# Attention keys normed span by span in the projections, value features last, and the norm's tiles in a new order

## What was changed

The norm takes the last tile first, loads tile by tile in a ring of six, and three fills (two of qi, the first span of small) run within it, between the transposes of two tiles. The rel products stand between the spans of the first feature. Features come as k, ka, v, va. The key norm (square, sum by the `halves_sum` matmul, logarithm, exponential, product) moves from the branches into the projections, three sums for each feature of keys, and ka is stored normed. Loads of weights, grow and U are issued in another order. In the branches the sums are gone, the value transposes 2 and 3 come after the band, and SyncE issues loads by use.

```diff
+TILE_ORDER = [NT - 1] + list(range(NT - 1))
+X_RING, EARLY_FILLS = 6, 3
+
+
+def ready_at(a, b):
+
+    return max(j for j, t in enumerate(TILE_ORDER) if tile_col(t) < b and tile_col(t) + tile_rows(t) > a) + 1
...
-        for t, (lo, hi) in enumerate(parts):
-            n = tile_rows(lo)
-            src = x_hist[tile_col(lo):tile_col(lo) + n * (hi - lo)].rearrange("(t p) d -> p t d", p=n)
-            sp.dma_start(xt[:n, lo:hi], src).then_inc(x_loaded[t], 16)
-            if t == 0:
-                sp.dma_start(consts[:], const_tab).then_inc(consts_in, 16)
-            if t == 1:
-                with nc.allow_non_contiguous_dma(reason="norm_w by partition"):
-                    sp.dma_start(nwT[:], norm_w.rearrange("l (k p) -> p (l k)", p=P)).then_inc(nw_loaded, 16)
-            if t == len(parts) - 2:
-                weights.load_feature(sp, 0)
+        def load(j):
+            n, c = rows_of(j), tile_col(TILE_ORDER[j])
+            if j >= X_RING:
+                sp.wait_ge(scaled, j - X_RING + 1)
+            sp.dma_start(xt[:n, j % X_RING], x_hist[c:c + n]).then_inc(x_loaded[j], 16)
+
+        load(0)
+        sp.dma_start(consts[:], const_tab).then_inc(consts_in, 16)
+        load(1)
+        with nc.allow_non_contiguous_dma(reason="norm_w by partition"):
+            sp.dma_start(nwT[:], norm_w.rearrange("l (k p) -> p (l k)", p=P)).then_inc(nw_loaded, 16)
+        load(2)
         weights.load_own(sp, 0)
+        load(3)
+        weights.load_feature(sp, 0)
+        for j in range(4, NT - 1):
+            load(j)
+        weights.load_own(sp, 1)
+        load(NT - 1)
         weights.load_feature(sp, 1)
-        weights.load_own(sp, 1)
         weights.load_feature(sp, 2)
...
+            if t == 5:
+                early_fills.scalar(act, 0)
+                early_fills.scalar(act, 1)
+            if t == 8:
+                early_fills.scalar(act, 2)
...
+            if t in (2, 3, 6):
+                early_fills.tensor(pe, {2: 0, 3: 1, 6: 2}[t])
...
-    BANKS, STAGES, Y = 8, 3, 3
+    BANKS, FIRST_BANK, STAGES, Y = 8, 4, 3, 3
     BY_DVE = ("decay", "kk")
-    BY_DRAM = ("ka", "va", "za", "zb", "ga", "gb")
+    BY_DRAM = ("va", "za", "zb", "ga", "gb")
 
     def __init__(self):
 
         self.features = [("k", f, OFF_KB + P * f) for f in range(H)]
-        self.features += [("va", f, OFF_VA + P * f) for f in range(KA)]
-        self.features += [("v", f, OFF_VB + P * f) for f in range(H)] + [("ka", f, OFF_KA + P * f) for f in range(KA)]
+        self.features += [("ka", f, OFF_KA + P * f) for f in range(KA)]
+        self.features += [("v", f, OFF_VB + P * f) for f in range(H)] + [("va", f, OFF_VA + P * f) for f in range(KA)]
 
         own = lambda what, off, w: [(what, n, off + 2 * P * n) for n in range(w // (2 * P))]
         self.own = own("qi", OFF_QI, WA) + own("qa", OFF_QA, WA) + own("qb", OFF_QB, D) + own("za", OFF_ZA, WA)
         self.own += own("zb", OFF_ZB, D) + own("ga", OFF_GA, D) + own("gb", OFF_GB, D)
         self.slots = len(self.features)
-        fills = [("small", s) for s in range(len(spans(T)))]
-        fills += [("qi", f) for f in range(4)] + [("small_turned",)]
-        fills += [("rel", h, s) for h in range(H) for s in range(len(spans(T)))] + [("decay",)]
+        fills = [("qi", 0), ("qi", 1), ("small", 0), ("small", 1), ("qi", 2), ("qi", 3), ("small", 2), ("small_turned",)]
+        rel = [("rel", h, s) for h in range(H) for s in range(len(spans(T)))]
         self.own_of = {}
         at = 2
         for n, (what, f, _) in enumerate(self.features):
-            fills += [(what, f, s) for s in range(len(spans(T)))]
+            for i in range(len(spans(T))):
+                fills += [(what, f, i)] + (rel[H * i:H * i + H] if n == 0 else [])
+                if what == "ka" and i:
+                    fills += [("ksum", f, i - 1)]
+                if H < n <= H + KA and i == 0:
+                    fills += [("ksum", n - H - 1, len(spans(T)) - 1)]
+            if n == 0:
+                fills += [("decay",)]
...
+        def save_keys(f):
+            sp.wait_ge(k_scaled, f + 1)
+            sp.dma_start(dram["ka"][f], key_home[f]).then_inc(saves.ka[f], 16)
...
+        load_feature(3)
+        load_own(2)
+        load_own(3)
         read(sp, ("small", last_span))
         sp.dma_start(kiT[DH:P], kiT[0:DH]).then_inc(ki_twice, 16)
-        o = 2
+        o = 4
         for n in range(plan.slots):
-            upto = 2 + -(-(len(plan.own) - 2) * (n + 1) // plan.slots)
-            if n + 3 <= plan.slots:
+            upto = max(o, 2 + -(-(len(plan.own) - 2) * (n + 1) // plan.slots))
+            if n and n + 3 <= plan.slots:
                 load_feature(n + 3)
             for o in range(o, upto):
                 load_own(o)
             o = upto
             if n == plan.slots - 2:
                 early_loads(sp)
-            if n == 0:
+            if n == 1:
                 sp.wait_ge(grow_saved, 16 * NT)
-                for h in range(E):
-                    load_grow(h)
+                load_grow(0)
+                load_grow(1)
+            if 2 <= n < E:
+                load_grow(n)
             if E <= n - 1 < H:
                 load_grow(n - 1)
+            if H + 2 < n <= H + 2 + KA:
+                save_keys(n - H - 3)
...
+        if what == "small":
+            tiles = ready_at(*spans(T)[key[1]])
+            pe.wait_ge(normed.high, 2 * tiles)
+            pe.wait_ge(normed.low, tiles)
+            pe.wait_ge(normed.low_by_dve, tiles)
+        if what == "qi":
+            pe.wait_ge(normed.own, 2)
+            if n + plan.FIRST_BANK >= plan.BANKS:
+                pe.wait_ge(normed.weighted, 2 * NT)
...
+        elif what == "ksum":
+            f, (a, b) = key[1], spans(T)[key[2]]
+            pe.wait_ge(k_squares, len(spans(T)) * f + key[2] + 1)
+            last = nc.tensor.matmul(out[:, 0:b - a], halves_sum, key_norm[f][:, a:b], start=True, stop=True)
...
+        if what == "ka":
+            f, (a, b) = key[1], spans(T)[key[2]]
+            if a == 0:
+                free_keys(act, f)
+            act.wait_ge(filled, no[key] + 1)
+            nc.scalar.activation(key_norm[f][:, a:b], src[:, 0:b - a], ACT.Square).then_inc(k_squares, 1)
+            nc.scalar.activation(key_home[f][:, a:b], src[:, 0:b - a], ACT.Copy).then_inc(read_act, 1)
+            return
+        if what == "ksum":
+            f, (a, b) = key[1], spans(T)[key[2]]
+            act.wait_ge(filled, no[key] + 1)
+            nc.scalar.activation(key_norm[f][:, a:b], src[:, 0:b - a], ACT.Ln, scale=1.0 / DH,
+                                 bias=eps[:, 0:1]).then_inc(read_act, 1)
+            if key[2] == last_span:
+                read(act, key)
+                nc.scalar.activation(key_norm[f], key_norm[f], ACT.Exp, scale=-0.5).then_inc(k_rooted, 1)
...
+            if 4 <= slot < H + 4 and key[2] == last_span - 1:
+                save_u(slot - 4)
...
+        def norm_keys(f):
+
+            if f == 0:
+                dve.wait_ge(kw_loaded, 32)
+            dve.wait_ge(k_rooted, f + 1)
+            nc.vector.scalar_tensor_tensor(key_home[f], key_home[f], space.kw[:, 0:1], key_norm[f], ALU.mult,
+                                           ALU.mult).then_inc(k_scaled, 1)
...
-    S = range(len(spans(T)))
-    head = [[("row",), ("q_norm",)]] + [[("vtr", f, g)] for f in range(KA) for g in range(3)]
-    head += [[("qT",)]] + [[("ksq", f)] + [("ksum", f, s) for s in S] for f in range(KA)]
-    head += [[("kexp", f) for f in range(KA)], [("knorm", f) for f in range(KA)]] + [[("band", c)] for c in range(4)]
+    values = lambda f: [[("vtr", f, g)] for g in range(3)]
+    head = [[("row",), ("q_norm",)]] + values(0) + values(1) + [[("qT",)]] + [[("band", c)] for c in range(4)]
+    head += values(2) + values(3)
...
         saves.wait_y(sp)
+        for f in range(KA):
+            sp.wait_ge(saves.ka[f], 16)
         load_tokens(sp, 0)
-        load_values(sp, 0)
-        load_values(sp, 1)
         sp.wait_ge(saves.step, HIDE_STEPS)
         sp.dma_start(bias_sb[:], rel_bias).then_inc(tables_loaded, 16)
         sp.dma_start(table_sb[:], table).then_inc(tables_loaded, 16)
         load_tokens(sp, 1)
         with nc.allow_non_contiguous_dma(reason="one weight per partition"):
             sp.dma_start(gw[:], gdn_norm_w.rearrange("l d -> d l")).then_inc(gw_loaded, 16)
-            for j, w in enumerate((q_norm_w, k_norm_w)):
-                for half in range(2):
-                    sp.dma_start(nw[DH * half:DH * half + DH, j:j + 1],
-                                 w.rearrange("l d -> d l")).then_inc(nw_loaded, 16)
...
+        load_values(sp, 0)
         load_inverse(0)
+        load_values(sp, 1)
         load_inverse(1)
         load_keys()
-        load_values(sp, 2)
-        load_values(sp, 3)
         read(sp, ("row",))
         sp.dma_start(dram["band"], row_sb[:]).then_inc(row_saved, 16)
         sp.wait_ge(row_saved, 16)
-        wait_filled(sp, ("vtr", KA - 1, 2))
```

(204 more changed lines are left out.)

177 lines of the change are left out of this document (66 added, 111 removed).

## The computation

```python
h = rms_norm(x, norm_w)
p = h @ w_in      # split: qa, ka, va, za | qi, ki, wi | qb, kb, vb, zb, bb, ab | ga, gb
# branch a: 8 heads of 64; the indexer's scores keep the 256 best causal keys of each query
q, k = rms_norm(qa, q_norm_w), rms_norm(ka, k_norm_w)          # per head
score = sum_h wi[h] * relu(qi[h] @ ki.T)
ya = (softmax(q @ k_sel.T / 8 + t5_bias) @ v_sel * silu(za)) @ w_proj_a
# branch b: gated delta rule, 8 heads of 128
qg, kg, vg = silu(causal_conv4(concat(qb, kb, vb)))
ob = gated_delta_rule(l2(qg), l2(kg), vg, g(ab), sigmoid(bb))
yb = (rms_norm(ob, gdn_norm_w) * silu(zb)) @ w_proj_b
out = x + (sigmoid(ga) * ya + sigmoid(gb) * yb) @ w_out
```

## Where the time went without the edit

| what | value |
|---|---|
| median time (2 runs) | 684.21 us (683.27 to 685.15) |
| the profiled execution's own time | 683.99 us |
| its span (slowest core, core 0) | 682.4 us |
| spans of the other cores | 662.8 to 678.1 us |
| TensorE busy | 612.2 us, 90% |
| VectorE / ScalarE / GpSimd busy | 450.4 / 303.1 / 143.9 us |
| mean granted TensorE clock, core 0 | 0.967 |
| 0 to 47 us: TensorE busy, DMA share | 19.63 us, 0.81 |
| 92 to 125 us: TensorE busy, DMA share | 28.60 of 33 us, 0.94 |
| 125 to 420 us: TensorE busy | 289.24 of 295 us |
| 460 to 475 us: TensorE busy, granted clock | 4.77 of 15 us, 0.60 |
| 475 to 510 us: TensorE busy, granted clock | 30.31 of 35 us, 0.88 |
| 510 to 640 us: TensorE busy | 122.70 of 130 us |

### Its profile

The page is one execution under the profiler, slowest core; times in us unless marked ns, Lnnn a source line. Parts: engine busy times, 40 slices in busy tenths (PEclk is TensorE's granted clock), DMA queues, the critical chain, the costliest instruction groups (busy, mean ns, idle before and its releaser), DMA issues.

```text
span 682.4 us, 11214 instructions; the slowest of 8 cores (662.8 to 682.4 us)
## 1 busy us (share of the span) xinstructions
PE 612.2 (90%) x4469; PEld 553.2 (81%) x4469; DVE 450.4 (66%) x710; ACT 303.1 (44%) x631; POOL 143.9 (21%) x103
## 2 busy tenths in 40 slices
PE   2569897999997999999999999984888899999888
PEld 1459796999996999999999999983766788888643
DVE  2940755378684659999999999915448765756510
ACT  5633722456675465212344123231673766463500
POOL 0341033333222121231233233401002100000000
PEclk9999898999997999999999999995988989999999
DMA  8954069455655565389444433686563440394920
GB/s 213 236 59 94 15 151 243 133 169 161 166 146 171 180 188 171 106 148 278 135 134 136 149 115 135 195 247 203 114 151 101 101 102 23 86 292 157 325 80 31
DMA packets 138854, 103.03 MB, mean 151 GB/s; under 512 B 38316, under 2 KB 127260, under 8 KB 138732
## 3 DMA queue, kind: packets, MB, share of 16 engines
q1 hardware_dynamic: 121540, 82.04, 45.2%
q10 hardware_dynamic: 17264, 20.29, 8.4%
HBM read 80.04 MB, written 22.00 MB: 150 GB/s over the span
## 4 chain that ended last, share of the span: by engine, by line
PE 70%; DMA 9%; issue 7%; ACT 7%; DVE 4%; POOL 3%; SPq 1%; ACTq 0%; DVEq 0%; POOLq 0%
PE bank L97 14%; PE bank L88 11%; PE bank L89 11%; PE bank L90 11%; DMA U_dram<-early_free 3%; PE bank L1257 3%; DMA own_raw<-in_w_in 3%; PE bank L1306 2%; PE bank L1221 2%; PE bank L649 2%; PE bank L1286 2%; PE bank L1299 2%; DMA xt<-in_x_hist 2%; PE bank L1385 2%; PE bank L1363 1%
## 5 line engine op out<-in xcount | busy, mean ns | idle before, releaser
L88 PE MATMUL bank<-h_high,w_high 128*128 128x352 f32 (+3 forms) x600 | 197.7, 330 | 4.9 <-DVE h_low L232 4.9
L89 PE MATMUL bank<-h_low,w_high 128*128 128x352 f32 (+3 forms) x600 | 193.7, 323 | 0.0
L90 PE MATMUL bank<-h_high,w_low 128*128 128x352 f32 (+3 forms) x600 | 193.3, 322 | 0.0
L88 PEld LDWEIGHTS bank<-h_high,w_high 128*128 128x128 f32 (+1 forms) x600 | 112.9, 188 | 5.9 <-ACT h_high L215 5.3
L89 PEld LDWEIGHTS bank<-h_low,w_high 128*128 128x128 f32 (+1 forms) x600 | 112.7, 188 | 0.7
L90 PEld LDWEIGHTS bank<-h_high,w_low 128*128 128x128 f32 (+1 forms) x600 | 112.7, 188 | 0.3
L857 DVE SCALAR_TENSOR_TENSOR early_free<-early_free,cw 128x1040 f32<-128x1040 f32 x48 | 85.7, 1784 | 27.3 <-ACT early_free L736 26.2
L552 POOL CAST w_high<-w_raw 128x1024 fp32r<-128x1024 f32 x24 | 29.6, 1233 | 246.6 <-PE bank L90 238.5
L699 ACT ACTIVATE early_free<-bank 128x352 f32<-128x352 f32 (+3 forms) x77 | 31.5, 451 | 96.5 <-PE bank L90 87.6
L97 PE MATMUL bank<-own_raw,h_own 128*128 128x256 f32 x256 | 59.9, 389 | 4.4 <-DMA own_raw<-in_w_in 4.4
L554 POOL TENSOR_TENSOR w_low<-w_raw,w_high 128x1024 fp32r<-128x1024 f32 x24 | 62.5, 2606 | 2.0
(11 more groups left out here) (221 smaller groups left out, 964.6 us busy)
## 6 DMA issues: line engine op xcount, KB each, us to landing
own_raw<-in_w_in SPq DMA_DIRECT2D x22, 1024.0 KB, 7.9
w_raw<-in_w_in SPq DMA_DIRECT2D x24, 512.0 KB, 8.8
y_dram<-early_free ACTq DMA_DIRECT2D x16, 576.0 KB, 3.2
branch_space<-y_dram SPq DMA_DIRECT2D x18, 512.0 KB, 5.7
early_free<-grow_dram SPq DMA_DIRECT2D x8, 576.0 KB, 7.5
U_dram<-early_free ACTq DMA_DIRECT2D x8, 576.0 KB, 6.5
branch_space<-U_dram SPq DMA_DIRECT2D x8, 512.0 KB, 7.5
branch_space<-in_w_proj_b SPq DMA_DIRECT2D x2, 2048.0 KB, 13.7
```

The lines of the kernel that those rows point to most:

```text
L88: nc.tensor.matmul(out, w_high, x_high, start=(k == 0), stop=False)
L89: nc.tensor.matmul(out, w_high, x_low, start=False, stop=False)
L90: last = nc.tensor.matmul(out, w_low, x_high, start=False, stop=(k == len(ws) - 1))
```

## A guess before measuring

TensorE, 90% busy, was taken to bound the whole kernel, with gains in its few idle stretches. Terms of 5 + 4.4 + 6 + 2.5 made about 18 us less: 666 us, 655 to 677 in 8 cases of 10.

## Timing with the edit

The edit cost 2.8% of the run time.

The changed kernel takes 702.76 us (median of 11 runs, 698.36 to 709.54) against 684.21 us (10 runs, 678.19 to 692.67). The ratio is 1.028, with a 95% interval of 1.023 to 1.033: slower by 2.8%, where 2.7% less was forecast. Medians are over all executions of a kernel; ratios and their intervals leave out the slower state, which some executions show whatever the kernel.

What follows compares the result with a forecast made beforehand.

Steps and rivals of the forecast that it cites:

- the key sums were to lose their waits in the projections: Key sums moved from branches to projections: keep roughly 8 us on TensorE, lose waits and the chain after them, 6 us.
- a way to lose: Early fills delay the norm 10 us or more, x tiles land later, key sums' 8 us stall the projections; about 688 us.
- 6 and 2.5 us were counted as won: Tail: 6 us from the key sums' waits and chain, about 2.5 of the 9.0 us wait behind the inverse's first load.
- the 8.5 us: Tail: the 6 us of key sums' waits and chain, with the 2.5 us from a shorter SyncE queue before X's store.
- X's store: Tail: two value loads, 2.4 us together, leave SyncE's queue ahead of this store; about 2.5 us of 9.0 goes.
- The start: Norm and first loads: net 5 us from three early fills, 4.4 us from the own_raw wait.
- 5 us from running three fills early: Start: two qi fills and one small span run inside the norm; the 4.9 us wait mostly goes, net 5 us.
- 4.4 us from loading the own weights earlier: Early loads: the 4.4 us wait for own_raw should go, as its loads now precede the grow loads.
- the 6 to 8 us that were forecast: Start: early fills queue before the next transposes, whose gaps swallow only part; the norm ends 6 to 8 us later.
- Their 10 us: Start: two qi fills and one small span, taken as about 10 us of TensorE work moved inside the norm.
- 16.5 us (8 of sums, 6 and 2.5): Branches: roughly 8 us of sums move out, 6 us of waits and chain go, about 2.5 us behind the inverse goes.

## Looking back

### Why the prediction was wrong

The forecast was 666 us, 18 us less; the kernel took 702.76 us, 18.5 us more. The main cause is one position in VectorE's order: four postponable rounds of the top-256 search stand ahead of the product that ends the norm of a key, ScalarE waits for that product, and TensorE for ScalarE. With the product moved ahead of the rounds the kernel took 681.76 us, the time of the kernel before. A second cause, worth 12 us by itself, stands at the head of the branches: nothing hides a trip through DRAM any more.

**The step that failed most: the key sums were to lose their waits in the projections.** The forecast said that the key sums would keep their roughly 8 us on TensorE and lose their waits when moved. The 8 us are right (four key features take 7.7 us longer than value features once nothing waits). The waits were not lost but grew from 4.7 us in the branches to 15.3 us in the projections, and the four features took 86.0 us instead of the 60.3 of the value features that stood there before. The squares of key 2 and key 3 reuse the buffer of key 0 and key 1, which is free only after VectorE's last product of that key, and that product stood behind four top-8 rounds, 10.3 us of VectorE. ScalarE, in order, waited 12.2 and 9.9 us for it, TensorE stood 9.3 and 5.3 us at the first sum of the two keys, and its granted clock fell to 0.81 and 0.92 in those two features. With the product moved ahead of the four rounds, and nothing else changed, the kernel took 681.8 us instead of 702.8, and the four features 68.0 us, on all eight cores (85.9 to 88.0 in the changed kernel). That one position in VectorE's order is worth 21 us by the medians and 18.5 by the mean span of the eight cores: the whole slowdown. The stall was named in the forecast as a way to lose, but as a matter of the 8 us of sums; which engine's order would hold the sums up was not asked, though VectorE was busy for 11.4 of 16.9 and 14.2 of 14.8 us in the features that stood there.

On the same stretch, the Trainium skill, "ScalarE: Activation LUTs", "What ACT_TABLE_LOAD costs", gives about 1283 ns for a table load; the trace agrees, with 1.28 us each. Square, logarithm, exponential and copy alternate here, and ScalarE is busy for 18.9 of 19.7 us in the second key feature. That was no stall by itself: with VectorE's order mended and all table loads in place, TensorE was busy for 19.1 of 19.6 us there.

**The head of the branches: 6 and 2.5 us were counted as won, and new waits were made.** The forecast took away the waits of the key sums and the chain behind them (6 us; the 4.7 us of waits there are gone) and part of the 9.0 us behind the inverse (8.6 after, so 0.4 instead of 2.5). It did not ask what the removed jobs had hidden. The band's row goes through DRAM, 18.8 us from VectorE's copy to the first band product. Before, all value transposes and the key sums stood ahead of the band; now half of the transposes do, and TensorE waited 12.7 us, at a granted clock of 0.59 from 480 to 500 us. The last value feature, now loaded behind the tokens of later tiles, was waited for 7.1 us. With all value transposes ahead of the band and their loads issued before it comes back, the kernel took 690.9 instead of 702.8 us. With this and VectorE's order together it took 673.7 us, 1.3% under the kernel before (ratio 0.980 to 0.994).

Even so the 8.5 us did not come. From the last feature on, TensorE is idle for 26.8 us in the kernel before, 42.0 in the changed kernel and 28.4 with both orders mended (means of the eight cores). That part is 8.0 us shorter than before with both orders, and that is about the work of the sums that left it (7.7 us). Which waits took the place of the old ones there was not tried one by one.

On the band's trip: the 12 KB store of the row shows 8.0 us from its issue to the next issue that waited for it (475.39 to 483.41), of which SyncE waited 7.1; it followed the issue of four key loads of 520 KB. The Trainium skill, "DMA: Bandwidth & Descriptors", "Anatomy of one DMA — SWDGE (gpsimd) path", gives about 2 us of fixed cost for a DMA that GpSimd issues, most of it the receipt of the write; this store, which SyncE issued, took four times that. Whether the key loads held it up was not tried.

**X's store.** X is the inverse, which VectorE and GpSimd make and which goes through DRAM. SyncE's queue was thought to hold back its store, so that removing two value loads of 2.4 us would bring it forward by 2.5. The queue did get shorter: from its first load of tokens to the store of X it took 14.3 us (443.28 to 457.60), where it had taken 19.0 (432.58 to 451.58). But it began 10.7 us later. That first load waits for the last store of y, which was issued at 440.03 us instead of 429.74, behind VectorE's last convolution; VectorE was about 10 us later there, and its elimination ended at 441.4 instead of 431.1. TensorE's last feature began only 6.0 us later, so that the 4.7 us won in the queue were lost ahead of it and the wait stayed (8.6 against 9.0). The step missed that queue and X alike depend on VectorE's progress. One gap in it shows in the trace: VectorE was idle for 19.1 us in one piece after the third key, while ScalarE waited 18.5 us for the store of a key whose buffer the next feature needed. Whether that gap makes X late was not tried.

**The start: more was won than forecast, and not by the cause named.** Forecast were 5 us from running three fills early, in the gaps of the norm, and 4.4 us from loading the own weights earlier. The second feature began 6.7 us earlier and the third 13.1, so 6.4 more came where the wait for the own weights (own_raw) had been. But the three early fills are worth 1 to 3 us by the second feature, not 5: with the fills run after the norm, everything else being the new kernel, it began 1.2 us later on the slowest core and 3.0 later in the mean of the eight cores, and traces of kernels with one and the same start differ by up to 2.4 us in that mean. The kernel then took 702.95 us, against 702.76, with an interval of some 6 us to either side. The fills did not hold up the norm by the 6 to 8 us that were forecast, but by 0.8 us. Their 10 us were also too much by the rows they came from: half of the 7.3 us of qi and a third of the 14.1 of the small spans make 8.3; in the changed kernel they took 9.3. What they won was lost after the norm, 5.6 us by the first feature (3.0 of it a wait for the split of a tile) and on this core 3.4 in the stage of that feature and the indexer's products. The rest of the 6.7 comes from what else was done there (the order of tiles and loads, spans that start before all tiles are normed, the indexer's products between the spans); which of them was not tried.

**Not foreseen, and a gain:** 7.5 us more were won at the eighth feature, where TensorE before waited 5.0 us for VectorE's take of the inner products of the keys, which in turn waited 10.0 us for the store of U. The store is now issued one span earlier, and the wait is not in the trace after. After the wait, TensorE's 18 products took 4.2 us instead of 2.2, so wait and slow start make 7.1 of the 7.5 us. That is the slowest core of the kernel before; in the mean of the eight cores this stretch became 3.4 us shorter. It was not run by itself.

The sum as it was, on the slowest cores: start and loads +22 us, key features -25.7, the rest of the projections -2.2, the part from the last feature on -8: together -14 us, the difference of the two profiled spans (682.4 and 696.4). In the means of the eight cores: +17.3, -26.7, -3.0 and -6.8, together some -19. Of the key features' loss 7.7 us are the sums, which only moved there. The last part lost although they had left it: where the forecast had it shorter by 16.5 us (8 of sums, 6 and 2.5), it became 6.8 longer.

### What to carry to other kernels

Work moved off a stage's path becomes a link between the engines of the stage it moves to: for each buffer that it borrows, find the instruction that frees it and count what stands ahead of that instruction in its engine's order. When jobs are taken out of an in-order list, ask what latency they were hiding, here an 18.8 us trip through DRAM. A step of 1.3 us behind 10.3 us of work that could wait cost 21 us of the kernel, and one statement moved gave it back.

### What the runs showed that was not expected

- A stall costs more than its waits: TensorE waited 15.3 us for the squares, but the four features gave back 18.0 us when the cause went. In the third and fourth, 14.6 us of it were idle time, and for 3.4 us TensorE was busy longer, at a granted clock of 0.81 and 0.92; with the stall gone it was 1.00.
- The first small span began 10.2 us earlier, in the gaps of the norm, and at the second feature 1 to 3 us of that were left. In the time of the whole nothing of it shows (702.95 against 702.76 us, with some 6 us of interval to either side).
- TensorE's eight transposes of a tile took 1.97 us each time in the run with the fills after the norm, where the column of the granted clock says 1.00 from 0 to 36 us. In the changed kernel the same eight took 1.09 us behind an early fill (at 28.19 us), where that column says 0.83 from 20 to 40 us. So in the norm it does not tell how fast the short groups run.
